# Second block: key projection ahead of three pooling chunks, scores two pairs ahead, and table loads of ScalarE placed by hand

### What does this kernel compute?

```python
def _attend(q, k, v, mask, sink):          # 8 heads, 2 key heads, head dim 64
    s = jnp.einsum('bkgqd,bksd->bkgqs', q, k) * HEAD_DIM ** -0.5
    s = jnp.where(mask, s, -jnp.inf)       # context keys, and a window of 128 tokens
    p = jax.nn.softmax(jnp.concatenate([s, sink], axis=-1), axis=-1)[..., :-1]
    return jnp.einsum('bkgqs,bksd->bkgqd', p, v)
# second block's mixer: h = modulate(rmsnorm(x)); q, k, v, u = h @ w_in_cd
#   q, k: rmsnorm over each head, rotation by position; heads = _attend(...)
#   pooled = windows of 2, 4, 8, 16 over u, each less u itself, times pool_w and pool_scale
#   y = concat(heads, pooled) @ w_out_cd;  x = x + gate * y;  rmsnorm, then the experts
```

### Which lines change?

The key chunk is projected behind the first pooling chunk instead of behind the fourth, and the square sums and rotations are moved with it; the values are projected in two halves, with the keys' rotation between them. Nine filler matmuls ahead of the swap become three. The scores of consecutive units lie in four PSUM banks (0, 1, 6, 7), so that the scores of a pair wait for the exponentials of the pair before the last; VectorE takes the maxima of a pair before it normalises the pair before it. One weight slab is freed one projection later (`proj_mm` 23). Ahead of some roots and exponentials a function of one column (`table_for`) is put where ScalarE would otherwise wait.

```diff
--- before.py
+++ after.py
@@ -462,7 +462,7 @@
         AB_HIGH, AB_SPLIT = (0, 8, 12, 16, 18), (0, 12, 16, 20, 22)
 
         cd_slabs = [piece(30 + j) + (used,) for j, used in enumerate(
-            ((proj_mm, 18), (proj_mm, 24), (proj_mm, 22), (pool_mm, 1), (out_mm, 12), (out_mm, 16)))]
+            ((proj_mm, 18), (proj_mm, 24), (proj_mm, 23), (pool_mm, 1), (out_mm, 12), (out_mm, 16)))]
         stream_b = cd_slabs
         NB_ = len(stream_b)
         assert NB_ == RING
@@ -673,7 +673,7 @@
             if layer == 0:
                 return n % 2, prob[:, n % 2, :], n % 2
-            return n % 2, sqb[:, n % 4, :], n % 4
+            return (0, 1, 6, 7)[n % 4], sqb[:, n % 4, :], n % 4
 
         def ab_bank(n):
             return (0, 1, 2, 3, 7)[n % 5]
@@ -695,8 +695,13 @@
             eps = cc("eps")
 
+            def table_for(func):
+
+                act.activation(es[:, 3, :], eps, func)
+
             def norm_stats(call, full, ready):
 
+                table_for(ACT.Sqrt)
                 if not (isinstance(call, int) and call == 0):
                     act.wait_ge(h_ready, call * KC)
                 for k in range(KC):
@@ -829,15 +834,28 @@
                         proj_n["qk"][g0 + c] = base + c + 1
                     group_modulate(3, 1)
                     act.wait_ge(setup_done, 3)
-                    for n in range(BC):
-                        qsq(g0 + n, n, NX)
-                        evac(base + 4 + n, upad[:, n, PPAD:PPAD + NX], ps[:, n, 0:NX])
-                        qstd(g0 + n, NX)
-                    evac(base + 8, qk[:, QC, :], ps[:, 0, :])
-                    proj_n["qk"][g0 + QC] = base + 9
+                    def pooled(c):
+                        n = base + (4, 6, 7, 8)[c]
+                        evac(n, upad[:, c, PPAD:PPAD + NX], ps[:, n - base & 3, 0:NX])
+
+                    proj_n["qk"][g0 + QC] = base + 6
+                    qsq(g0, 0, NX)
+                    pooled(0)
+                    qstd(g0, NX)
+                    qsq(g0 + 1, 1, NX)
+                    qstd(g0 + 1, NX)
+                    evac(base + 5, qk[:, QC, :], ps[:, 1, :])
+                    qsq(g0 + 2, 2, NX)
+                    pooled(1)
+                    qstd(g0 + 2, NX)
+                    qsq(g0 + 3, 3, NX)
+                    pooled(2)
+                    qstd(g0 + 3, NX)
+                    qsq(g0 + QC, QC, 512)
+                    pooled(3)
+                    qstd(g0 + QC, 512)
+                    table_for(ACT.Exp)
                     evac(base + 9, vtok, ps[:, 1, :].rearrange("p (n d) -> p n d", n=4))
-                    qsq(g0 + QC, QC, 512)
-                    qstd(g0 + QC, 512)
                 act.wait_ge(swap_mm, layer + 2)
                 act.activation(kswap, ps[:, SWAP, :], ACT.Copy).then_inc(swap_ev, 1)
                 units = attention_units(layer)
@@ -1217,12 +1238,12 @@
                     if n >= 4:
                         pe.wait_ge(proj_ev, base + n - 3)
 
-                def values(w):
-                    for n in range(4):
+                def values(w, tiles):
+                    for n in tiles:
                         for k in range(KC):
                             ins = pe.matmul(ps[:, 1, n * P:n * P + P], hT[:, n // 2, k, (n % 2) * P:(n % 2) * P + P], w[:, k, P:2 * P],
                                             start=k == 0, stop=k == KC - 1)
-                    ins.then_inc(proj_mm, 1)
+                    return ins
 
                 if full:
                     wq = 512
@@ -1301,23 +1322,38 @@
                                 group_sum(3, 7, k)
                         mm_chunk(ps[:, c, 0:NX], w, c * P, lat).then_inc(proj_mm, 1)
                     w1, w2 = take_cd(1), take_cd(2)
-                    for n in range(BC):
-                        bank_free(4 + n)
-                        mm_chunk(ps[:, n, 0:NX], w1 if n < 2 else w2, ((n + 2) % 4) * P, lat).then_inc(proj_mm, 1)
-                        qss(g0 + n, n, NX)
-                        if n >= 1:
-                            qrot(g0 + n - 1, n - 1)
-                    bank_free(8)
-                    mm_chunk(ps[:, 0, :], w1, 0, both).then_inc(proj_mm, 1)
+
+                    def pooled(c):
+                        n = (4, 6, 7, 8)[c]
+                        bank_free(n)
+                        mm_chunk(ps[:, n % 4, 0:NX], w1 if c < 2 else w2, ((c + 2) % 4) * P, lat).then_inc(proj_mm, 1)
+
+                    pooled(0)
+                    qss(g0, 0, NX)
+                    bank_free(5)
+                    for k in range(KC):
+                        ins = pe.matmul(ps[:, 1, :], w1[:, k, 0:P], both(k), start=k == 0, stop=k == KC - 1)
+                        if k == 4:
+                            qss(g0 + 1, 1, NX)
+                            qrot(g0, 0)
+                    ins.then_inc(proj_mm, 1)
+                    pooled(1)
+                    qss(g0 + 2, 2, NX)
+                    qrot(g0 + 1, 1)
+                    pooled(2)
+                    qss(g0 + 3, 3, NX)
+                    qrot(g0 + 2, 2)
+                    pooled(3)
+                    qss(g0 + QC, QC, 512)
+                    qrot(g0 + 3, 3)
                     bank_free(9)
-                    values(w1)
-                    qrot(g0 + 3, 3)
-                    qss(g0 + QC, QC, 512)
+                    values(w1, (0, 1))
                     qrot(g0 + QC, QC)
+                    values(w1, (2, 3)).then_inc(proj_mm, 1)
                 if full:
                     mod_sum(1, 4)
                 else:
-                    spin(9, 4)
+                    spin(3, 4)
                 pe.wait_ge(rope_ready, g0 + QKC)
                 pe.matmul(ps[:, SWAP, :], cc("swap"), qk[:, QC, :], start=True, stop=True).then_inc(swap_mm, 1)
                 pe.wait_ge(swap_ev, layer + 2)
@@ -1333,7 +1369,7 @@
                 def scores(pair):
 
                     n0, _, kind = pair[0]
-                    pe.wait_ge(ex_ready, n0)
+                    pe.wait_ge(ex_ready, n0 if full else n0 - 2)
                     for t in range(QT if kind == 2 else 1):
                         for n, h, _ in pair:
                             o, j = (h % 2) * DH, h // 4
@@ -1342,13 +1378,13 @@
                                 ins = pe.matmul(ps[:, n % 2, t * NX:t * NX + NX], qk[o:o + DH, h // 2, NX + t * P:NX + t * P + P],
                                                 kk[o:o + DH, NX:512], start=True, stop=True)
                             else:
-                                ins = pe.matmul(ps[:, n % 2, :], qk[o:o + DH, h // 2, kind * P:kind * P + P], kk[o:o + DH, :],
+                                ins = pe.matmul(ps[:, unit_place(layer, n)[0], :], qk[o:o + DH, h // 2, kind * P:kind * P + P], kk[o:o + DH, :],
                                                 start=True, stop=full)
                             if full and t == (1 if kind == 2 else 0):
                                 ins.then_inc(sc_mm, 1)
                     for n, _, _ in () if full else pair:
                         c0 = P if kind == 0 else 0
-                        pe.matmul(ps[:, n % 2, c0:c0 + P], ident_h[:, :], trineg_h[:, :] if kind == 0 else band1_h[:, :], start=False, stop=True).then_inc(sc_mm, 1)
+                        pe.matmul(ps[:, unit_place(layer, n)[0], c0:c0 + P], ident_h[:, :], trineg_h[:, :] if kind == 0 else band1_h[:, :], start=False, stop=True).then_inc(sc_mm, 1)
 
                 def values_of(pair):
 
@@ -2163,13 +2199,6 @@
                             step(ins, 1)
 
                 for s in range(len(units) + 1):
-                    for n, h, kind in units[s - 1] if s >= 1 and not full else ():
-                        _, p, u = unit_place(layer, n)
-                        dve.wait_ge(ex_ready, n + 1)
-                        dve.wait_ge(sums_ready, n + 1)
-                        link(dve.tensor_tensor(sm[:, u, 0:1], sm[:, u, 0:1], es[:, u, :], ALU.add))
-                        link(dve.reciprocal(sm[:, u, 0:1], sm[:, u, 0:1]))
-                        dve.tensor_scalar(p, p, sm[:, u, 0:1], None, ALU.mult).then_inc(pn_ready, 1)
                     for n, h, kind in units[s] if s < len(units) else ():
                         bank, _, u = unit_place(layer, n)
                         k = 2 if kind == 2 else 1
@@ -2179,6 +2208,13 @@
                         else:
                             link(unit_max(n, u, ps[:, bank, :].rearrange("p (b k) -> p b k", b=1))[0])
                             dve.tensor_scalar(nb[:, u, 0:1], mx[:, u, 0:1], pc("sink", h, 1), -1.0, ALU.max, ALU.mult).then_inc(nb_ready, 1)
+                    for n, h, kind in units[s - 1] if s >= 1 and not full else ():
+                        _, p, u = unit_place(layer, n)
+                        dve.wait_ge(ex_ready, n + 1)
+                        dve.wait_ge(sums_ready, n + 1)
+                        link(dve.tensor_tensor(sm[:, u, 0:1], sm[:, u, 0:1], es[:, u, :], ALU.add))
```

(2 more changed lines are left out.)

### What does the profiler show before the change?

How to read it: one execution, slowest core, us unless ns; L and a number is a source line. 1 busy time by engine, 2 the same in 40 slices (tenths; PEclk the granted TensorE clock), 3 DMA queues, 4 the chain that set the end, 5 groups by cost and what they waited for, 6 DMA issues and landing times.

```text
span 2362.2 us, 31756 instructions
## 1 busy us (share of the span) xinstructions
PE 2199.3 (93%) x12582; PEld 1440.0 (61%) x12582; DVE 1120.1 (47%) x1974; ACT 581.6 (25%) x1119; POOL 12.7 (1%) x20
## 2 busy tenths in 40 slices
PE   7988989999899989699999999999999999999998
PEld 5744654444343347474344444468898998898997
DVE  5588441111111135632222222165888776688876
ACT  4445332121111123421111111122331002343101
POOL 0000000000000010000000000000000000000000
PEclk9989999999999999999999999999999999999999
DMA  8298158888999993126999999953244446234452
GB/s 333 105 378 346 66 204 350 358 357 335 430 375 429 429 389 147 72 107 258 416 422 411 426 416 426 417 221 137 108 172 165 181 181 239 80 136 161 179 190 113
DMA packets 49133, 629.90 MB, mean 267 GB/s; under 512 B 5776, under 2 KB 6800, under 8 KB 11536
## 3 DMA queue, kind: packets, MB, share of 16 engines
q1 hardware_dynamic: 44000, 611.28, 63.9%
q10 hardware_dynamic: 2880, 9.44, 1.0%
q0 software_dynamic: 2160, 7.87, 0.8%
HBM read 614.41 MB, written 14.16 MB: 266 GB/s over the span
## 4 chain that ended last, share of the span: by engine, by line
PE 76%; DVE 11%; DMA 7%; ACT 4%; issue 2%; SPq 0%; ACTq 0%; DVEq 0%
PE ps L1549 9%; PE ps L1602 9%; PE ps L1152 7%; PE ps L1153 7%; PE ps L1154 7%; DMA ring<-in_ex_up 5%; PE ps L1580 5%; PE ps L1618 4%; PE ps L1503 4%; PE ps L1679 3%; PE ps L1681 3%; PE ps L1680 3%; DVE cat L2091 2%; PE ps L1158 2%; PE ps L1538 1%
## 5 line engine op out<-in xcount | busy, mean ns | idle before, releaser
L1154 PE MATMUL ps<-hn_hi,w_lo 128*128 128x256 f32 x992 | 282.7, 285 | 0.0
L1602 PE MATMUL ps<-ring,E 128*64 128x512 f32 x1152 | 259.0, 607 | 14.1 <-DMA ring<-in_ex_up 12.4
L1549 PE MATMUL ps<-ring,E 128*64 128x512 f32 x1024 | 226.0, 594 | 1.3 <-ACT E L930 1.3
L1602 PEld LDWEIGHTS ps<-ring,E 128*64 128x64 f32 x1152 | 87.7, 140 | 182.1 <-issue 180.5
L1154 PEld LDWEIGHTS ps<-hn_hi,w_lo 128*128 128x128 f32 x992 | 192.3, 194 | 0.0
L2365 DVE TENSOR_TENSOR E<-E,ps 128x512 f32<-128x512 f32 x18 | 12.4, 689 | 367.4 <-PE ps L1602 367.4
L1549 PEld LDWEIGHTS ps<-ring,E 128*64 128x64 f32 x1024 | 72.5, 137 | 137.8 <-issue 137.6
L1152 PE MATMUL ps<-hn_hi,w_hi 128*128 128x256 f32 x512 | 146.7, 287 | 2.4 <-DVE hn_lo L2486 2.4
L1153 PE MATMUL ps<-hn_lo,w_hi 128*128 128x256 f32 x512 | 146.3, 286 | 0.0
L1152 PE MATMUL ps<-hn_hi,w_lo 128*128 128x256 f32 x480 | 139.1, 290 | 5.3 <-DVE E L2563 3.7
L2454 DVE TENSOR_TENSOR w_lo<-ring,w_hi 128x4096 fp32r<-128x4096 f32 x32 | 141.6, 4425 | 1.1
(11 more groups left out here) (508 smaller groups left out, 3902.3 us busy)
## 6 DMA issues: line engine op xcount, KB each, us to landing
ring<-in_ex_down SPq DMA_DIRECT2D x64, 2048.0 KB, 12.3
ring<-in_ex_gate SPq DMA_DIRECT2D x64, 2048.0 KB, 13.7
ring<-in_ex_up SPq DMA_DIRECT2D x64, 2048.0 KB, 14.5
ring<-in_w_layer SPq DMA_DIRECT2D x56, 2048.0 KB, 8.2
ring<-in_w_static SPq DMA_DIRECT2D x33, 2048.0 KB, 13.6
y_rows<-E ACTq DMA_DIRECT2D x36, 256.0 KB, 8.4
E<-in_w_layer SPq DMA_DIRECT2D x2, 2048.0 KB, 12.9
cat<-in_w_layer SPq DMA_DIRECT2D x2, 2048.0 KB, 17.3
```

Source lines behind the costliest of these rows:

```text
L1154: return pe.matmul(out, lo, xhi, start=False, stop=last)
L1549: ins = pe.matmul(ps[half(u), 2 + w, :], xg[:, k, half(u)], slab(2 * w + u, (KC, DE))[:, k, :], start=k == 0, stop=k == KC - 1)
L1602: ins = pe.matmul(ps[half(u), 2 + w, :], xg[:, k, half(u)], slab(2 * w + u, (KC, DE))[:, k, :], start=k == 0, stop=k == KC - 1)
```

### What were the times without the change?

| | before |
|---|---|
| time, median of 3 runs | 2364.24 us (2363.72 to 2369.67) |
| time of the profiled execution | 2363.93 us |
| its span | 2362.2 us |
| PE, DVE, ACT busy over the span | 93%, 47%, 25% |
| chain that ended last | PE 76%, DVE 11%, DMA 7%, ACT 4%, issue 2% |
| key and pooling projections, values, rotations (from the first `qss` to the swap) | 918.0 to 958.7 us |
| attention of the second block (first scores to the last normalising) | 960.4 to 1001.1 us |
| table loads of ScalarE, each | 1283 ns |
| last square, table load, and root of the norm behind the mixer | 1040.30, 1040.74, 1042.03 us |

### What did the forecast say?

Chains between TensorE, ScalarE and VectorE, not one engine, were taken to bound the second block's attention half. Minus 7.9 (projections), plus 2 (attention), minus 1.8 (other tables) gave 7.7 us off 2364.2, hence 2356.6 us, range 2351 to 2361.5.

### Faster or slower?

The kernel needs nearly the same time, 0.28% less.

The changed kernel takes 2358.5 us (median of 12 runs, 2352.79 to 2364.8) against 2364.81 us (12 runs, 2360.04 to 2369.67). The ratio is 0.9972, with a 95% interval of 0.9962 to 0.9981: about 6.6 us faster. The profiled execution took 2359.13 us, its span is 2357.4 us, and the busy shares are as before (PE 93%, DVE 47%, ACT 25%).

The account below looks back on a forecast made before the run.

Parts of the forecast that it names:

- the projections: Second block's query/key/value projections: the earlier key chunk, split values and three fillers bring the swap forward, minus 7.9 us.
- the attention: Second block's attention: the exp table load goes but the new order lengthens each turn; VectorE's stretch 39.4 to 41.4, plus 2 us.
- the other table loads: Loads outside the attention: most already ran under a wait, so placing them gives only minus 1.8 us.
- from the key rotation to the swap: End of the second block's projections: 0.4 us rotation, 3.6 us half the values, 1.6 us three fillers.
- the wait ahead of it: Second block's projections: about 6.8 us from the last pooling chunk to the key rotation.
- The ring that was named: Second block's attention: scores to maxima 1.33 us, maxima 1.70, normalising 1.57, last transposes 0.6; one turn 5.2 us.
- slow scores and transposes in all eight turns: Attention rival: idle TensorE gets a lower clock, these take 1.9 us not 1.1; total about 2366 us; chance of slower 0.04.
- the exp table: First pair of the second block's attention: its 1.28 us load stands on the path and goes.
- The norm behind the second mixer, The norm of the first block: Table load behind a norm's last square: only 0.3 to 0.5 us exposed at each norm, to be gained.
- The first statistics of the last stage: Start of the last stage: about 1 us of table load is exposed and to be gained.

### Why was the prediction right, and which steps missed?

The forecast was 2356.6 us (2351 to 2361.5); measured was 2358.5. The direction and the range held, but the sum came out close partly by luck. In the trace the projections gained 1.4 us less than forecast and the attention cost 2.1 us more, while the other table loads gained about 1.2 us more.

**Main cause of the gain: the second block's projections, 6.5 us.** From the first square sum to the swap matmul the kernel needed 34.27 us against 40.75. With this part alone in the kernel before, the distance was 34.27 us too and the kernel took 2354.54 us, ratio 0.9948 (0.9926 to 0.9969). Two things make it up: with nine fillers put back the distance was 36.85 us, so fewer fillers are worth 2.6 us; the other 3.9 come from the keys' 3.35 us reciprocal, which now runs while TensorE multiplies values. TensorE's waits show it, in its timeline first before and then changed:

```profile
946.85 1.13 PE L1193 MATMUL ps<-sqb,con 128*128 128x512 f32 x2 [0.77 <-ACT sqb L742]
952.92 1.22 PE L1199 MATMUL ps<-E,con 128*128 128x256 f32 x2 [4.95 <-DVE E L2074]
```

```profile
952.90 0.70 PE L1220 MATMUL ps<-E,con 128*128 128x256 f32 x2 [1.86 <-DVE E L2110]
```

Of 5.72 us of waiting around the keys' normalising 1.86 are left. In the times this part alone is worth 7 to 17 us, more than the 6.5 of the trace, and the rest is not explained.

**The step that was too large: from the key rotation to the swap, forecast as 5.6 us.** With it the projections were to give 7.9 us. The mechanism was right, the size was not: the distance was 7.04 us (952.90 to 959.94), while the 6.8 us forecast for the wait ahead of it came out as 6.9. The second half of the values took 5.36 us, not 3.6. TensorE had waited 1.86 us ahead of the key rotation, and the granted clock of the stretch behind was 0.70, a mix of its two levels, 1.2 and 2.4 GHz. In all five profiles that have this order and no filler in the gap the half took 5.36 us; in the one with three fillers in the gap it took 3.73 us at a granted clock of 1.00. The kernel before had a like fall (0.79 and 0.82 granted from 950 to 959 us), but there it fell on the key rotation and the fillers. The Trainium skill's page "TensorE: Matmul & The Clock Gate", in its part on the clock gate, says that the throttled state is the default and that activity releases it; the filled gap agrees with that.

**Right mechanism, undersized: the attention, forecast as plus 2 us, measured plus 4.1.** The stretch from the first maximum to the last normalising grew from 39.36 to 43.44 us. The ring that was named is there: TensorE can issue scores only behind the last pair's transposes, these wait for the normalising, and that now comes behind the maxima. A turn took 5.33 us (5.2 forecast) against 4.05 before without pooling. What was missed are slow turns: three of the changed kernel's took 6.20, 6.33 and 6.02 us, with scores or transposes at the low clock; they exceed the others by 2.6 us together. The prediction had named slow scores and transposes in all eight turns as the way to a slower kernel; they came in three. With the whole old attention put back the stretch was 39.26 us and the kernel took 2355.19 us, ratio 0.9951 against 0.9972. Given the four banks, the loss is VectorE's new order: with only that order put back, four score banks and scores two pairs ahead kept, the stretch was 36.70 us, the stage 6.7 us shorter than the changed kernel's, and the time 2353.44 us.

**Confirmed: the exp table.** Before, the constants of the first pair were ready at 962.70 us and its exponential began at 964.08, behind a load of 1.28; after, the first exponential follows the start of the first maximum by 1.04 us instead of 2.32. The Trainium skill's page "ScalarE: Activation LUTs", section "What ACT_TABLE_LOAD costs", gives 1283 ns for the load, which every load here shows, and 2.66 us for a whole switch with its drain. Of the drain nothing is seen here, where ScalarE had been idle for over 2 us when the load came, nor at the last stage's statistics below, where the load follows ScalarE's last operation by 0.01 us: the measured 1.28 us decides.

**Undersized, and with a cost left out: the other table loads, forecast as minus 1.8 us.** The norm behind the second mixer gained 0.5 us (1.31 us from the last square's end to the root before, 0.79 after). The norm of the first block gained 0.1, not 0.3, for its root had to wait 1.22 us for TensorE in any case. The first statistics of the last stage, forecast as about 1 us, gained 1.28 directly: from the square to the root 2.46 us before and 1.18 after, as the timeline of ScalarE shows, first before and then changed:

```profile
1556.81 1.06 ACT L1007 ACTIVATE sqb<-xT 128x1024 f32<-128x1024 f32 x1 [3.94 <-DVE xT L2647]
1557.77 0.19 ACT L1007 ACTIVATION_READ_ACCUMULATOR sqb<-xT 128x1 f32 x1
1557.97 1.28 ACT L1008 ACT_TABLE_LOAD   x1
1559.27 0.29 ACT L1008 ACTIVATE rs<-ss,con 128x1 f32<-128x1 f32 x1
```

```profile
1558.92 1.06 ACT L1026 ACTIVATE sqb<-xT 128x1024 f32<-128x1024 f32 x1 [2.36 <-DVE xT L2683]
1559.88 0.19 ACT L1026 ACTIVATION_READ_ACCUMULATOR sqb<-xT 128x1 f32 x1
1560.10 0.29 ACT L1027 ACTIVATE rs<-ss,con 128x1 f32<-128x1 f32 x1
```

And they gained as much again behind it, through TensorE's clock. TensorE's first transposition of that stage waited 1.73 us before and 0.37 after:

```profile
1560.60 1.09 PE L1698 MATMUL ps<-con,hT 128*128 128x128 f32 x8 [1.73 <-DVE hT L2481]
```

```profile
1561.43 1.09 PE L1734 MATMUL ps<-con,hT 128*128 128x128 f32 x8 [0.37 <-DVE hT L2517]
```

From its start to that of the next transposition the same work took 8.5 to 8.8 us in the three profiles without hand-placed loads (granted clock 0.83 from 1560 to 1570 us before) and 7.2 us in the five with them (1.00). So this place is worth 2.9 us between these two profiles. Against it stands a cost that the prediction did not have: at the kernel's first norm the load had run behind the squares, under a wait for TensorE, and the hand-placed one stands in front of the squares, where nothing is waited for. The first square came 1.64 us behind the operation ahead of it instead of 0.12, in all five profiles with the load. The root behind was 1.5 us later for it, of which 0.5 us were left at 177 us.

**The sum as measured:** minus 6.5 (projections), plus 4.1 (attention, the exp table in it), minus 0.5, 0.1 and 2.9 (other tables), plus 0.5 (first norm) is minus 5.4 us, and the interval of the ratio allows 4.5 to 9.0 us. The times do not resolve the tables: with the old attention the kernel took 2355.19 us with the hand-placed loads and 2354.54 without. What stays open is how much of the remainder belongs to the change: the stretch behind the attention was 2.4 us shorter and the first block's attention, which no run edits, 4.0 us longer in the profile of the changed kernel, and single profiles cannot say how often each kernel meets a clock fall there.

### What carries over to other kernels?

More buffers between two engines give nothing, or less, if the consumer's order is turned at the same time: draw the ring through every engine's program order before the order is changed, and count what stands between one issue and the next. A long operation on VectorE is best hidden by moving its input earlier under matmuls that are needed anyway; fillers behind it are a cost of their own once the wait has moved. A table load is worth placing by hand only where the trace shows ScalarE loading while its operand is already there, and only in a place where ScalarE waits: at the first norm it had no wait to hide in and cost 1.5 us.

### What did the runs show of the hardware?

- A wait of 1.86 us of TensorE was followed by 32 matmuls in 5.36 us instead of 3.73, at the same place in all five profiles with the key chunk's new place and no filler in the gap; in the one profile with three filler matmuls in the gap it was gone.
- The same instructions behind the attention took 6.2 us in five profiles and 8.6 to 9.0 us in three, by the clock alone (the last product with the values took 2.0 us on the fast level and 2.9 to 3.4 on the slow one). The page "TensorE: Matmul & The Clock Gate" of the Trainium skill says in its part on the clock gate that the moment at which the clock is released varies from run to run; whether that is what happens here no run shows. Before a stage's difference is ascribed to an edit, the parts that the edit does not touch have to be compared.
- At the last stage's statistics TensorE's wait fell from 1.73 to 0.37 us, and the work behind it from 8.8 to 7.2 us, at a granted clock of 1.00 instead of 0.83. A wait that is shortened can give back more than its own length.
- A reciprocal on VectorE took 3.35 us for 512 columns and 1.75 us for 256, where a multiplication with a gain took 0.75 and 0.48: the longest single operation in each chunk's chain.
